# ScalarE's order in an attention step: the copy of the transposed probabilities before the exponential of the newest head

**Profiler page.** The page is one execution under the profiler, slowest core; times in us unless marked ns, Lnnn a source line. Parts: engine busy times, 40 slices in busy tenths (PEclk is TensorE's granted clock), DMA queues, the critical chain, the costliest instruction groups (busy, mean ns, idle before and its releaser), DMA issues.

```text
span 814.7 us, 13268 instructions
## 1 busy us (share of the span) xinstructions
PE 735.3 (90%) x5221; PEld 635.3 (78%) x5221; DVE 556.6 (68%) x1027; ACT 391.4 (48%) x651; POOL 42.6 (5%) x39
## 2 busy tenths in 40 slices
PE   5999999999999999798899999999559989898784
PEld 5989999999998999676678999987537767676531
DVE  3244967888743887998753566565869888788537
ACT  4347752559327232344555523111347877688502
POOL 0000000000000000000000000000010111010064
PEclk8999999999999999999999999999669999999977
DMA  7333123120432342324110791840638999999263
GB/s 230 112 111 96 61 55 97 50 90 4 145 108 82 102 140 62 109 65 142 56 42 16 267 348 53 243 159 27 219 100 279 380 382 389 388 367 382 69 232 116
DMA packets 94878, 129.85 MB, mean 159 GB/s; under 512 B 10656, under 2 KB 77216, under 8 KB 94816
## 3 DMA queue, kind: packets, MB, share of 16 engines
q1 hardware_dynamic: 89152, 112.22, 40.9%
q0 software_dynamic: 3360, 12.06, 4.3%
q10 hardware_dynamic: 2304, 4.72, 1.5%
HBM read 109.03 MB, written 19.81 MB: 158 GB/s over the span
## 4 chain that ended last, share of the span: by engine, by line
PE 68%; DVE 13%; issue 7%; ACT 6%; DMA 5%; SPq 0%; POOL 0%; ACTq 0%; DVEq 0%; POOLq 0%
PE pp L824 26%; PE pw L1166 12%; PE pp L1022 5%; PE pp L1189 5%; PE pp L804 3%; PE pw L882 2%; ACT w_hi L1258 2%; DVE w_lo L1703 2%; PE pp L1152 2%; PE pw L991 1%; PE pw L1057 1%; DVE Lm L1892 1%; DMA xtok<-in_x_prompt_dram 1%; PE pw L1230 1%; PE pp L780 1%
## 5 line engine op out<-in xcount | busy, mean ns | idle before, releaser
L824 PE MATMUL pp<-x_hi,w_hi 128*128 128x288 f32 (+1 forms) x608 | 188.1, 309 | 2.6 <-DVE w_lo L1703 1.2
L824 PE MATMUL pp<-x_lo,w_hi 128*128 128x288 f32 (+1 forms) x608 | 179.8, 296 | 0.0
L824 PE MATMUL pp<-x_hi,w_lo 128*128 128x288 f32 (+1 forms) x608 | 179.6, 295 | 0.0
L824 PEld LDWEIGHTS pp<-x_hi,w_hi 128*128 128x128 f32 (+1 forms) x608 | 115.0, 189 | 10.4 <-issue 7.4
L824 PEld LDWEIGHTS pp<-x_lo,w_hi 128*128 128x128 f32 (+1 forms) x608 | 114.1, 188 | 0.2
L824 PEld LDWEIGHTS pp<-x_hi,w_lo 128*128 128x128 f32 (+1 forms) x608 | 113.9, 187 | 0.0
L1703 DVE TENSOR_TENSOR w_lo<-w_raw,w_hi 128x2048 fp32r<-128x2048 f32 (+1 forms) x30 | 67.1, 2236 | 42.6 <-ACT w_hi L1258 42.4
L2145 DVE TENSOR_TENSOR glo<-wgu,ghi 128x1024 fp32r<-128x1024 f32 x64 | 76.8, 1220 | 18.6 <-ACT ghi L1534 18.4
L1534 ACT ACTIVATE ghi<-wgu 128x1024 fp32r<-128x1024 f32 x64 | 65.6, 1053 | 21.6 <-DMA wgu<-in_w_up_dram 21.6
L1166 PE MATMUL pw<-ghi,xTh 128*112 128x512 f32 x128 | 52.9, 413 | 14.7 <-issue 14.7
L1258 ACT ACTIVATE w_hi<-w_raw 128x2048 fp32r<-128x2048 f32 (+1 forms) x30 | 56.0, 1865 | 5.2 <-ACT gring L1294 4.1
(11 more groups left out here) (339 smaller groups left out, 1608.7 us busy)
## 6 DMA issues: line engine op xcount, KB each, us to landing
w_raw<-in_w_in_dram SPq DMA_DIRECT2D x23, 1024.0 KB, 5.4
wgu<-in_w_gate_dram SPq DMA_DIRECT2D x16, 1024.0 KB, 11.6
wgu<-in_w_up_dram SPq DMA_DIRECT2D x16, 1024.0 KB, 14.1
wd<-in_w_down_dram SPq DMA_DIRECT2D x16, 1024.0 KB, 9.3
ys_d<-ysb SPq DMA_DIRECT2D x16, 448.0 KB, 11.5
gates_d<-gring ACTq DMA_DIRECT2D x16, 288.0 KB, 2.1
w_raw<-in_w_out_dram SPq DMA_DIRECT2D x4, 1024.0 KB, 6.9
gates_early<-gates_d SPq DMA_DIRECT2D x4, 576.0 KB, 4.5
```

Source lines behind the costliest of these rows:

```text
L824: mm = pe.matmul(pp[0:wide, b, 0:HT], lw, rx, start=(k == 0 and y == 0), stop=(k == last and y == 2))
```

**Timings so far.**

| what | value |
|---|---|
| time, median of 3 runs | 819.32 us (818.86 to 822.15) |
| time of the profiled execution | 816.84 us |
| span of the profile | 814.7 us |
| TensorE matmul (PE) busy | 735.3 us, 90% |
| VectorE (DVE) busy | 556.6 us, 68% |
| ScalarE (ACT) busy | 391.4 us, 48% |
| chain that ended last | PE 68%, DVE 13%, issue 7%, ACT 6%, DMA 5% |
| first and last exponential of the attention (L1424) | start at 330.1 and 435.6 us |

**Reference program.**

```python
# 8 heads of 64; a query may see only its top-k keys (the mask)
logits = jnp.einsum('bthd,btjhd->bthj', q, k_sel) * ATT_SCALE
logits = jnp.where(valid[:, :, None, :], logits, -jnp.inf)
p = jax.nn.softmax(logits, axis=-1)
return jnp.einsum('bthj,btjhd->bthd', p, v_sel)
```

**Modification.** In every attention step ScalarE's two instructions change places. What they compute, what they wait for and the other engines' programs stay as they were.

```diff
             def attend(a):
+                if 0 <= a - AHEAD < NA:
+                    probs_copy(a - AHEAD)
                 if a < NA:
                     probs(a)
-                if 0 <= a - AHEAD < NA:
-                    probs_copy(a - AHEAD)
                 if a - AHEAD == NA - 1:
                     gates(0)
```

**Outcome.** Run time went down by 0.64%.

The kernel with the two instructions exchanged takes 813.37 us (median of 8 runs, 812.45 to 814.75) against 819.42 us in the runs beside it (8 runs, 817.64 to 822.15): 6.05 us less. The ratio is put at 0.9936 with a 95% interval of 0.9921 to 0.9951; the two medians alone give 0.9926, which lies inside it. By that interval the gain is between 4.0 and 6.5 us. The forecast was 814.0 us.

The account below looks back on a forecast made before the run. VectorE was taken as almost full before 373 us, TensorE as busier to 424 us and full after. Gains of 1.5, 4 and 0 us, together 5.5 us, gave 814.0 us, range 810.5 to 818.5.

Parts of the forecast that it names:

- The first stretch: Attention before 373 us: of 5.6 us of TensorE's waits, 1.5 us counted as gain, since VectorE has only 3.5 us to give.
- The later stretch: Attention from 373 to 424 us: 4 of the 5.0 us of TensorE's waits counted as gain; VectorE has 13 us to spare.
- The sum: Whole attention stretch: 1.5 us before 373 us, 4 us to 424 us and nothing after, together 5.5 us gained.
- After 424 us: End of the attention stretch: TensorE is full, 21.69 of 22.00 us, so no gain was counted.
- The later exponential: Attention: held-up exponentials make VectorE's normalisation wait, 0.2 us for each of 40 heads, 8 us lost, about 822 us; expected hidden.
- The gain reaching the end: After attention: what is gained, 5.5 us, should reach the kernel's end because the projections behind it run on a full TensorE.

**Why the prediction was right, and which of its terms were off.**

**The main cause.** In every even attention step ScalarE copied the transposed probabilities of an older head only after the exponential of the newest head, and that exponential waited for a mask that VectorE had only just made. From head 20 on the mask was late because its logits were: VectorE stood idle for 0.7 to 3.6 us before most even masks. Between heads 8 and 19 it was late because VectorE was busy, with no gap of 0.1 us between its instructions. TensorE's next transposes share one PSUM bank and waited for the copy. With the copy first these waits fell from 10.6 to 2.3 us, and the kernel from 819.42 to 813.37 us, where 814.0 us had been forecast. Of what is left of the waits, 2.0 us stand behind two conversions of weights on ScalarE, which the forecast did not name. With the copy first in even steps alone it took 814.0 us; in odd steps alone 818.88 us against 818.6 us for the kernel before beside it. With the copy still second but behind the exponential of the head before, whose mask was made a step earlier, it took 814.41 us; across the steps that is the same order of copies and exponentials as the change, with each exponential a step later. So what cost was that at even steps the copy stood behind the exponential of the newest head. How much of it is that exponential's wait for its mask and how much its own 0.4 to 0.7 us, these runs do not separate.

**Why the even steps.** TensorE makes logits for two heads at once, at even steps. There the mask, the exponential and the copy follow each other after the logits, and TensorE has, until the transposes of the next step, one set of transposes and nine projection matmuls to do meanwhile: in tile 2 the mask started at 380.95 us and the transposes that waited at 382.78 us, while the last projection matmul had started at 382.19 us. At odd steps ScalarE waits for the mask too (0.53 us at step 21), but TensorE makes the next logits before it comes to the transposes. So the copy had ended, at 384.74 us, 1.5 us before the transposes that need it, and nobody waited for it (start us, us, engine, line, what):

```profile
384.27 0.47 ACT L1435 ACTIVATE PT<-pw 128x384 f32<-128x384 f32 x1
...
386.27 0.55 PE L971 MATMUL pw<-ident,Lm 128*128 128x128 f32 x3
```

**The order inside an engine.** The trace of before shows the copy waiting with its input ready. At step 20 the transposes that it copies ended at 381.31 us; ScalarE stood idle until the exponential at 381.55 us, and the copy started at 382.17 us, 0.86 us after its input was there. The Trainium skill, page "TensorE: Matmul & The Clock Gate", section "Architectural detail: the array is 16× 32×32, not 1× 128×128", states that ScalarE's and VectorE's queues are strictly first in, first out. The trace agrees: in no step did the copy pass the exponential.

**The first stretch: 1.5 us forecast, some 0.5 us measured.** The forecast was that before 373 us VectorE, at 41.46 of 45.00 us, would give back only a part of the waits. That was right in kind and still too much. VectorE's masks start earlier than in the kernel before by 0.29 us at head 0, 0.83 us at head 8 and 0.83 us at head 19, so 0.54 us were won and then nothing. TensorE's waits for the copy in that stretch fell from 5.6 to 1.6 us, and its waits of the logits for the mask rose from 1.4 to 5.5 us: one wait became another. The chain of what ended last shows it in the kernel after (start us, us, what): from 352.88 to 377.72 us it runs over VectorE alone: mask, normalisation, selection, mask, and once a weight conversion.

```profile
353.05 0.42 DVE Lm L1892
353.48 0.09 DVE mx L1899
...
353.59 0.36 DVE Lm L1901
353.94 0.61 DVE top L1750
...
354.66 0.69 DVE wk L1752
355.37 0.42 DVE Lm L1892
```

My step that failed: I took VectorE's idle time in the window, 3.5 us, as time of which about half could be given back. Of the 3.5 us, 0.98 lie before the first mask and 0.59 before the mask of head 8; the rest are gaps of under 0.1 us between its instructions. Of the 0.59 us, 0.55 were given back. Between heads 8 and 19 VectorE had none to give: its masks start at the same distances in both kernels.

**The later stretch: 4 us forecast, 5.0 us measured.** The forecast took 4 of the 5.0 us that TensorE was recorded waiting for the copy from 373 to 424 us, as if the record were an upper bound. The lead of the masks grew from 0.83 us at head 19 to 5.82 us at head 34, whose mask starts at 423.80 us in the kernel before, by 5.0 us. The record is no upper bound: at step 20 the transposes started 0.59 us after the last projection matmul before the change and 0.14 us after it, 0.45 us saved, where the idle time shown was 0.29 us. A projection matmul is shown 0.29 us long while the next starts 0.13 us after it, so 0.16 us of such a wait lie under the end of a matmul. So I added up the times from the start of a projection matmul to the start of what follows it, over the whole attention stage (from the first logits to the last value matmul that reads the cache). Up to transposes they come to 15.7 us before and 5.9 us after the change (22 each): 9.8 us gone. Up to logits they went from 5.9 to 11.3 us (18 each), 5.4 us back; all other steps from start to start became 1.6 us shorter. 9.8 - 5.4 + 1.6 = 6.0 us, the amount by which the stage became shorter. Recorded waits alone give 10.6 - 2.3 = 8.3 us gone and 7.1 - 1.8 = 5.3 us back, or 3.0 us.

The Trainium skill, page "Perfetto Trace Analysis", section "Tensor Engine Instruction (MATMUL, LD_WEIGHTS)", states that the profiler estimates a matmul's end from its size and does not observe it. The trace fits this, with matmuls shown 0.29 us long that start 0.13 us apart; how the profiler makes the end no run here can show.

**The sum.** 0.54 in place of 1.5 us, 5.0 in place of 4 us, and 0.35 us where nothing was forecast: by the masks 5.9 us in place of 5.5. The errors of the first two terms were of about the same size and cancelled by luck. So the total of 5.5 us stands as close to the 6.05 us of the medians as it does although neither of its two terms was right in size.

**After 424 us: nothing forecast, 0.35 us measured.** The mask of head 34 leads by 5.82 us (423.80 and 417.98 us), that of head 38 by 6.17 us.

**The later exponential, feared as a cost.** The forecast named as its strongest danger that the exponentials, held up by the copy, would make VectorE's normalisation wait, 8 us in all. The copy now waits for TensorE's transposes and value matmuls in ScalarE's queue, and the exponential behind it. VectorE's normalisation waited 2.4 us for the exponential after the change and 0.3 us before, so the cost is there, but small against what was won. With the exponentials a whole step later it waited 9.1 us and the kernel still took only 814.41 us.

**The gain reaching the end.** It did: 6.05 us in the medians. The two profiles show 5.7 us at the first expert transposes and 2.4 us at the last (752.9 and 750.5 us), but from the first to the last they take 156.9 us in the profile of before, 160.2 us in that of after, and 158.5 to 159.1 us in the five other kernels, of which some have the old order and some the new. So the two profiled executions had a short expert part before and a long one after, and the 2.4 us are not put down to the change.

**What stays open.** With the copy first in even steps alone the attention stage was 4.9 us shorter and with the whole change 6.0 us (115.0 us before, 110.1 and 109.0 us), while in odd steps alone it became 0.5 us longer. The medians, 814.0 and 813.37 us, do not tell the last microsecond apart, and each of these lengths is one execution.

**What to carry to other kernels.**

Where an engine's step holds an instruction whose input is long ready and one that waits for something another engine is just making, put the ready one first if another engine waits for its result; or take the waiting one a step later, which here gave the same order of the two kinds and about the same time. Before counting the gain, look at who waits at the next place down: where VectorE was nearly full, 4 us of waits for the copy came back as waits for the mask. And read TensorE's lost time from the starts of its matmuls, not from the idle time shown: here the records gave 3.0 us net where the stage became 6.0 us shorter.

**What the runs showed of the hardware that was not expected.**

TensorE's waits are shorter in the record than what they cost: 0.29 us shown and 0.45 us saved at one step. Removing VectorE's selection from the stage, with the old order kept, brought 10.45 us (817.92 to 807.47 us), and the order of two instructions on ScalarE still brought 5.87 us behind it, about the 6.05 us that it brought with the selection in place. So the two gains added, though both engines feed one loop.
